# Up products over both input parts at once, and masks and positions of the twelve-head layers added on VectorE

## The edit

Four things change. (1) The high and the low part of the normalized input lie in one tile, and an up unit multiplies the high weights by both parts in one product of 512 columns, with the low weights by the high part after it in 256 columns. The two halves of the bank then hold partial sums: ScalarE copies the second half out, VectorE adds the first to it, and multiplies by the row scale as before. Each up unit takes two banks, with one set for each of the two units. The last up unit of a layer keeps the old form. (2) In layers 2 and 3 VectorE adds the causal mask (layer 2) or mask and slope times position (layer 3) as it moves the logits from PSUM to SBUF; row biases of layer 2 and the picked mask of layer 0 go in one product of 384 columns a head. (3) The low part of the first two tiles of a norm is formed before the last residual addition. (4) The very first unit's products are 240 columns wide in place of 128.

```diff
+    xn = at("xn", [P, 2, KT, T], R)
+    xn_high, xn_low = xn[:, 0, :, :], xn[:, 1, :, :]
...
+            def up(u, i, g, a_or_b):
+                wh, wl = w_views(u, 256)
+                for j in range(2):
+                    f, o = fill(("up", l, g, a_or_b, j), 2 * a_or_b + j, i, 2)
+                    if j == 0:
+                        fetched(u, i, 6)
+                    for k in range(KT):
+                        if i is None:
+                            normed(j, k)
+                        pe.matmul(o[:, :].rearrange("p (h t) -> p h t", h=2), wh[:, k, j * P:(j + 1) * P], xn[:, :, k, :],
+                                  start=k == 0, stop=False)
+                    for k in range(KT):
+                        last = pe.matmul(o[:, 0:T], wl[:, k, j * P:(j + 1) * P], xn_high[:, k, :], start=False, stop=k == KT - 1)
+                    last.then_inc(bank_full[f.bank], 1)
...
             g = GROUPS - 1
-            up(u, None, g, 0, 0)
-            up(u + 1, None, g, 0, 1)
+            up(u, None, g, 0)
+            up_narrow(u + 1, g)
...
                 for e in range(2):
                     h = 2 * p + e
                     r = slice(64 * e, 36 if e == 0 else ROWS)
-                    pe.matmul(o[e][:, c], sel_b[r, h:h + 1].broadcast_to([r.stop - r.start, P]), rows_b[r, 0:n],
-                              start=False, stop=False)
-                for e in range(2):
-                    last = pe.matmul(o[e][:, c.stop - P:c.stop], ident_b[:, :], causal_b[:, :], start=False, stop=True)
+                    pe.matmul(o[e][:, 0:3 * P], sel_b[r, h:h + 1].broadcast_to([r.stop - r.start, P]), rows_b[r, :],
+                              start=False, stop=True).then_inc(bank_full[LOGIT_BANK[j % 2] + e], 1)   # layer 2 only
...
-                        c = slice(80 * k, 80 * k + 128)
-                        last = split3(o[:, t * P:(t + 1) * P], xn_high[:, k, t * P:(t + 1) * P],
+                        c = slice(80 * k, 80 * k + 240)
+                        last = split3(o[:, t * T:t * T + 240], xn_high[:, k, t * P:(t + 1) * P],
...
                 high(a + 3, i)
+                for part in range(2 if g < GROUPS - 1 else 1):
+                    for j in range(2):
+                        f = FILLS["up", l, g, part, j].of(i)
+                        act.wait_ge(bank_full[f.bank], f.now)
+                        act.activation(up_half[:, 2 * part + j, :], psum[f.bank][:, T:2 * T], ACT.Copy).then_inc(half_ready, 1)
                 if g < GROUPS - 1:
                     high(a + 4, i)
...
                 low(a + 3, i)
-                if g < GROUPS - 1:
-                    low(a + 4, i)
...
-                for f, dst in ((fa, up_a), (fb, up_b)):
-                    dve.wait_ge(bank_full[f.bank], f.now)
-                    o = psum[f.bank][:, :].rearrange("p (j t) -> p j t", j=2)
-                    dve.tensor_tensor(dst[:, :, :], o, r, ALU.mult).then_inc(bank_empty[f.bank], 1)
+                for part, dst in ((0, up_a), (1, up_b)):
+                    for j in range(2):
+                        f = FILLS["up", l, g, part, j].of(i)
...
+                        dve.tensor_tensor(dst[:, j, :], psum[f.bank][:, 0:T], up_half[:, 2 * part + j, :],
+                                          ALU.add).then_inc(bank_empty[f.bank], 1)
...
+                    dve.tensor_tensor(dst[:, :, :], dst[:, :, :], r, ALU.mult).then_inc(up_ready, 1)
+                if g < GROUPS - 1:
+                    low(a + 4, i)
...
             for t, h in ((0, 0), (1, 0), (0, 1), (1, 1)):
+                if (t, h) == (1, 1):
+                    norm_low(n, xn_high, xn_low, gain, (0,))
...
+                            if l == 2:
+                                dve.tensor_tensor(masked, o[:, 0:3 * P], causal, ALU.add).then_inc(empty, 1)
+                            else:
+                                dve.scalar_tensor_tensor(masked, alibi, slope(2 * p + e), o[:, 0:3 * P],
+                                                         ALU.mult, ALU.add).then_inc(empty, 1)
```

More of the change, by code:

```diff
@@ L63, in constants @@
     put("anti", np.eye(P, dtype=np.float32)[::-1])
-    put("causal", np.where(r[:, None] >= r[None, :], 0, NEG).astype(np.float32))
+    past = np.where(r[:, None] >= r[None, :], 0, NEG).astype(np.float32)
+    causal = np.concatenate([past, np.zeros((P, P), np.float32), past], 1)
+    put("causal", causal)
     s = np.arange(T)
@@ L85, in constants, with slope, __init__ @@
     return c
+def slope(h):
+    return float(2.0 ** (-8.0 * np.float32(h + 1) / np.float32(S_HEADS)))
 class Fill:
-    def __init__(self, bank, before, i=None):
-        self.bank, self.before, self.i = bank, before, i
+    def __init__(self, bank, before, i=None, step=1):
+        self.bank, self.before, self.i, self.step = bank, before, i, step
     def of(self, i):
-        return Fill(self.bank, self.before, i)
+        return Fill(self.bank, self.before, i, self.step)
     @property
     def earlier(self):
-        return self.before if self.i is None else self.before + self.i
+        return self.before if self.i is None else self.i * self.step + self.before
     @property
     def now(self):
-        return self.before + 1 if self.i is None else self.i + (self.before + 1)
+        return self.before + 1 if self.i is None else self.i * self.step + (self.before + 1)
 def build(nc, A, out, scratch):
@@ L149, in tensor_c @@
         return const[:, CONST[name][0]:CONST[name][1]]
-    ident, anti, alibi, rowsel = (tensor_c(n) for n in ("ident", "anti", "alibi", "rowsel"))
+    ident, anti, alibi, causal, rowsel = (tensor_c(n) for n in ("ident", "anti", "alibi", "causal", "rowsel"))
     psum = [nc.alloc_psum_tensor(f"bank{b}", [P, 512], F) for b in range(8)]
@@ L490, in ffn, with up_narrow @@
             acc = []
[L492 to L495, removed]
+            def up(u, i, g, a_or_b):
[12 more added lines that the diff above has]
+                    last.then_inc(bank_full[f.bank], 1)
+                USED[u] = (bank_full[f.bank], f.before + 1, 2)
+            def up_narrow(u, g):
+                f, o = fill(("up", l, g, 1), 2)
+                fetched(u)
                 wh, wl = w_views(u, 256)
@@ L528, in down @@
                     USED[u] = (down_used, (GROUPS - 1) * l + g + 1, 2)
-            up(base, None, 0, 0, 0)
+            up(base, None, 0, 0)
             spread_rstd(n)
-            up(base + 1, None, 0, 0, 1)
-            up(base + 2, None, 1, 1, 0)
-            up(base + 3, None, 1, 1, 1)
+            up(base + 1, None, 0, 1)
+            up(base + 2, None, 1, 0)
+            up(base + 3, None, 1, 1)
             for b in range(4, 8):
@@ L567, in pair_logits @@
                     r = slice(e * 64, (e + 1) * 64)
-                    last = pe.matmul(o[e][:, c], q[r, p, t * P:(t + 1) * P], k[r, p, 0:n], start=True, stop=whole)
-                    if whole and t:
+                    last = pe.matmul(o[e][:, c], q[r, p, t * P:(t + 1) * P], k[r, p, 0:n], start=whole or t == 0,
+                                     stop=whole or (l == 3 and t == 1))
+                    if t and (whole or l == 3):
                         last.then_inc(bank_full[LOGIT_BANK[j % 2] + e], 1)
-                if whole:
-                    continue
+            if not whole and l == 2:
                 for e in range(2):
@@ L690, in dsa_logits @@
                     r = slice(e * 64, (e + 1) * 64)
-                    pe.matmul(o[e][:, c], ab_q[r, p, t * P:(t + 1) * P], ab_k[r, p, 0:n], start=True, stop=False)
+                    pe.matmul(o[e][:, c], ab_q[r, p, t * P:(t + 1) * P], ab_k[r, p, 0:n], start=t == 0, stop=False)
                 for e in range(2):
@@ L694, in dsa_logits @@
                         pe.matmul(o[e][:, c], anti_r[:, :], part[:, 2 * p + e, T - n:T], start=False, stop=False)
[L695 to L698, removed]
+            for e in range(2):
+                pe.matmul(o[e][:, 0:3 * P], ident_b[:, :], picked_b[:, :], start=False,
+                          stop=True).then_inc(bank_full[LOGIT_BANK[p % 2] + e], 1)
         def dsa_turned(p):
@@ L919, in _ @@
                     elif s == BEGIN[j]:
-                        if p == 0:
-                            pe.wait_ge(rows_ready, l - 1)
+                        if p == 0 and l == 2:
+                            pe.wait_ge(rows_ready, 1)
                         emptied(("q", l, p // 2))
@@ L1119, in group @@
                 if l < 2:
-                    for part, f, src, dst in ((0, fa, up_a, conv_a), (1, fb, up_b, conv_b2)):
+                    for part, src, dst in ((0, up_a, conv_a), (1, up_b, conv_b2)):
                         if part:
-                            act.wait_ge(bank_empty[f.bank], f.now)
+                            act.wait_ge(up_ready, 2 * n if i is None else i * 4 + 2 * n)
                         for j in range(2):
@@ L1431, in _ @@
                             act.wait_ge(neg_ready, h0 + 2 * j + e + 1)
```

(68 more changed lines are left out.)

59 lines of the change are left out of this document (25 added, 34 removed).

## What the kernel has to compute

```python
def conv_ffn(x, w_up, conv_w, conv_b, w_down):        # layers 0, 1
    h = x @ w_up
    hp = jnp.pad(h, ((0, 0), (CONV_WIDTH - 1, 0), (0, 0)))
    y = conv_b + conv_w[CONV_WIDTH - 1] * hp[:, CONV_WIDTH - 1:CONV_WIDTH - 1 + seq]
    for j in range(CONV_WIDTH - 1):
        y = y + conv_w[j] * hp[:, j:j + seq]
    a, b = jnp.split(y, 2, axis=-1)
    return (jax.nn.silu(a) * b) @ w_down

# layer 2 (fox_attention), F = cumsum(log f)
s = q @ k.T * scale + F[t] - F[s]; s = where(t >= s, s, NEG); softmax; @ v
# layer 3 (moba_attention; at 256 tokens one causal block)
s_own = q @ k.T * scale - slope[h] * (t - s); s_own = where(t >= s, s_own, NEG); softmax; @ v
# layers 2, 3
gu = hn @ w_gate_up[i]
h = h + (jax.nn.silu(gu[..., :D_FF_2]) * gu[..., D_FF_2:]) @ w_down[i]
```

## Where the time went without the edit

| | |
|---|---|
| median of 3 runs | 1341.65 us (1340.53 to 1342.06) |
| the profiled execution: own time, span | 1340.99 us, 1339.0 us |
| PE busy | 1310.8 us (98%), 9528 instructions |
| PEld busy | 1212.0 us (91%), 9528 |
| DVE busy | 911.8 us (68%), 1249 |
| ACT busy | 696.5 us (52%), 928 |
| granted TensorE clock, mean | 0.993 |
| granted clock, first of 40 slices | 8 tenths; all others 9 or more |
| HBM read | 221.02 MB, 166 GB/s over the span |
| chain that ended last | PE 85%, DVE 7%, ACT 4%, issue 2%, DMA 1% |

### One profiled run, no edit

One profiled execution on the slowest core, in us unless ns is written; L12 is line 12 of the kernel. 1 busy time (PEld: TensorE's weight loads), 2 busy tenths in 40 slices (PEclk: granted clock), 3 DMA queues, 4 the chain that ended last, 5 costly groups with the idle time before them and its releaser, 6 DMA issues.

```text
span 1339.0 us, 23489 instructions
## 1 busy us (share of the span) xinstructions
PE 1310.8 (98%) x9528; PEld 1212.0 (91%) x9528; DVE 911.8 (68%) x1249; ACT 696.5 (52%) x928; POOL 17.8 (1%) x34
## 2 busy tenths in 40 slices
PE   8999999999999999999999999999999999999998
PEld 7898899999899999999989887999999887999997
DVE  4786677777778876887777655755556654655555
ACT  5464654444778556644456655633335554533333
POOL 2000000000000001000000000000000000000000
PEclk8999999999999999999999999999999999999999
DMA  9643455555453347455546332655555434555551
GB/s 292 201 139 130 143 187 173 181 184 189 156 157 116 105 138 256 158 194 183 187 158 189 126 127 94 220 189 185 183 183 169 142 128 134 175 184 182 183 183 58
DMA packets 168920, 223.12 MB, mean 167 GB/s; under 512 B 5240, under 2 KB 150784, under 8 KB 168720
## 3 DMA queue, kind: packets, MB, share of 16 engines
q1 hardware_dynamic: 166480, 215.91, 49.1%
q0 software_dynamic: 1936, 5.54, 1.3%
q10 hardware_dynamic: 432, 0.64, 0.1%
HBM read 221.02 MB, written 1.06 MB: 166 GB/s over the span
## 4 chain that ended last, share of the span: by engine, by line
PE 85%; DVE 7%; ACT 4%; issue 2%; DMA 1%; DVEq 0%; ACTq 0%
PE bank L379 26%; PE bank L380 25%; PE bank L381 25%; DVE wlow L1480 2%; PE bank L811 2%; ACT whigh L1047 2%; PE bank L568 1%; PE bank L608 1%; DVE conv_b L1595 1%; PE bank L594 1%; DMA raw<-in_ffn_w_down 1%; ACT conv_a L1128 1%; PE bank L453 1%; DVE conv_a L1595 0%; PE bank L672 0%
## 5 line engine op out<-in xcount | busy, mean ns | idle before, releaser
L1480 DVE TENSOR_TENSOR wlow<-raw,whigh 128x2048 fp32r<-128x2048 f32 (+1 forms) x203 | 460.9, 2280 | 206.2 <-ACT whigh L1047 205.9
L379 PE MATMUL bank<-xn_high,whigh 128*128 128x256 f32 x1928 | 552.0, 286 | 3.8 <-ACT spread L1077 1.2
L1047 ACT ACTIVATE whigh<-raw 128x2048 fp32r<-128x2048 f32 x202 | 383.5, 1909 | 329.2 <-PE bank L381 323.7
L380 PE MATMUL bank<-xn_low,whigh 128*128 128x256 f32 x1928 | 547.3, 284 | 0.0
L381 PE MATMUL bank<-xn_high,wlow 128*128 128x256 f32 x1928 | 547.2, 284 | 0.0
L379 PEld LDWEIGHTS bank<-xn_high,whigh 128*128 128x128 f32 x1928 | 371.6, 193 | 11.2 <-issue 6.6
L380 PEld LDWEIGHTS bank<-xn_low,whigh 128*128 128x128 f32 x1928 | 371.6, 193 | 1.4
L381 PEld LDWEIGHTS bank<-xn_high,wlow 128*128 128x128 f32 x1928 | 371.5, 193 | 0.0
L379 PE MATMUL bank<-whigh,g_high 128*128 128x512 f32 x352 | 138.3, 393 | 4.0 <-DVE g_low L1612 3.6
L380 PE MATMUL bank<-wlow,g_high 128*128 128x512 f32 x352 | 137.4, 390 | 0.0
L381 PE MATMUL bank<-whigh,g_low 128*128 128x512 f32 x352 | 137.0, 389 | 0.0
(11 more groups left out here) (270 smaller groups left out, 1372.0 us busy)
## 6 DMA issues: line engine op xcount, KB each, us to landing
raw<-in_ffn_w_up SPq DMA_DIRECT2D x44, 1024.0 KB, 5.7
raw<-in_w_gate_up SPq DMA_DIRECT2D x44, 1024.0 KB, 5.1
raw<-in_ffn_w_down SPq DMA_DIRECT2D x22, 1024.0 KB, 5.0
raw<-in_w_down SPq DMA_DIRECT2D x22, 1024.0 KB, 4.9
raw<-in_c_w_in SPq DMA_DIRECT2D x16, 1024.0 KB, 5.5
raw<-in_ab_w_in SPq DMA_DIRECT2D x14, 1024.0 KB, 6.0
raw<-in_w_in_fox SPq DMA_DIRECT2D x10, 1024.0 KB, 5.5
raw<-in_w_in_moba SPq DMA_DIRECT2D x10, 1024.0 KB, 5.2
```

The source lines that it names most:

```text
L379: pe.matmul(o, lh, rh, start=start, stop=False)
L380: pe.matmul(o, lh, rl, start=False, stop=False)
L1047: act.activation(whigh[s][:, 0:w], raw[s][:, 0:w], ACT.Copy).then_inc(w_high, 1)
L1480: dve.tensor_tensor(wlow[s][:, 0:w], raw[s][:, 0:w], whigh[s][:, 0:w].bitcast(F), ALU.subtract).then_inc(w_low, 1)
```

## Expected

TensorE, by the pace at which products start, was taken to bound the kernel; 17 us for merges, 7 for masks and 3 for clock and joints, less 3 for softmax, made 24, shaded to 22: 1319.5 us, between 1311 and 1329.

## Measured

Faster: a run takes 1.7% less time than it did.

The changed kernel takes 1318.06 us (median of 4 runs, 1316.6 to 1319.9), against 1341.86 us for the kernel before (4 runs): a ratio of 0.9825, with a 95% interval of 0.9807 to 0.9843. That is 23.8 us less. The profiled execution took 1319.5 us, with a span of 1317.7 us and a mean granted clock of 0.995.

A forecast was written before the change was run, and what follows sets the result against it.

The forecast's parts named there:

- The size of one merge: Feed-forward up units: two narrow products merged into one wide save 0.0127 us; 1344 merges over 4 layers save 17 us.
- The earlier low part and the clock at the start: Joints between stages and the first unit: shorter joints and a clock kept up save 3 us together.
- The half on the joints: Joints between stages: forming the low part earlier shortens them, a share of 3 us not split further.
- The half on the clock: First unit: wider products may keep the clock up at the start, a share of 3 us not split further.
- Mask and bias products: Logits of layers 2 and 3: layer 3 loses all these products, layer 2 about half, saving some 7 us over twelve pairs.
- the longer way to the softmax: Logits: VectorE's mask additions delay the softmax scaling; TensorE may wait a few tenths a pair, 3 us back.
- VectorE may not keep up in the convolved layers: Convolved layers: if waits don't fit, TensorE waits over 1.1 us in each of 22 groups, giving 1345 us.

## Review

### Why the prediction was right, and where its terms were off

The time forecast was 1319.5 us, 22 us less than before; measured were 1318.06 us and 23.8 us less. The main cause is the one named: the kernel is bound by the pace at which TensorE starts products, and merging two products of 256 columns into one of 512 removes a fixed part of each, with the columns unchanged. Put alone into the kernel before, the wide products gave 14.0 us by the medians. With seven of eight of them split again in the changed kernel, and all else kept, 12.0 us came back.

The medians also hold differences of the granted clock. Executions at a mean clock of 0.998 can be set side by side: 1335.3 to 1335.9 us before, 1316.6 us after, 1323.47 us with the wide products alone, 1322.62 us with the masks put back on TensorE. So, to about 1 us, the wide products gave 12.2 us, the masks 6.0 us, both together 18.2 of the 19.0 us at one clock. The other 4.8 of the 23.8 us are clock.

- *The size of one merge, 0.0127 us, times 1344, is 17 us.* Right in kind, slightly large. Up units went from 5.76 to 5.58 us, 0.0115 us a merge, 15.5 us in all. The kernel with the wide products split again gives the same: 14 products more cost 0.16 us a unit. The Trainium skill, page "TensorE: Matmul & The Clock Gate", section "Wait — 56ns, not 53.3ns?", states a fixed cost of about 2.5 ns for each product at 2.4 GHz, on top of the columns. The traces agree that there is one, but in this stream it is four to five times as large (11.5 ns). Every product here loads its weights; whether that is the reason was not tested.
- *The earlier low part and the clock at the start together give 3 us, and the joints get shorter.* The half on the joints failed. A joint here is the stretch from the first transpose behind a stage to the end of the first up unit. The joints ahead of the four feed-forward layers became longer, 10.6 us where they were 10.0 us, although the unit in them is 0.18 us shorter. Some 0.8 us each were given back, 3.3 us of the 15.5 us, which leaves the 12.2 us. The cause is the order of the products in the first unit: eight wide ones in a row, each wanting a low part that comes 0.42 us after the last, and behind them eight narrow ones that need none. With the two kinds alternating in the first group the joints were 9.9 to 10.0 us, and the kernel took 1316.5 us. With the norm put back in its old order nothing changed that can be told (1318.47 us), so the early low part neither helped nor hurt. The half on the clock came out larger than the 3 us, but only part of it is shown to be the change's doing. In the profiled executions a fall to 1.2 GHz from 12.6 to 22.8 us shrank or went, and the second unit ended at 21.8 us in place of 26.0 us. With the first unit's products 128 columns wide again, it ended at 25.9 us in the profiled execution; two of the four executions took 1323.6 and 1324.1 us, and the other two 1318.1 us, as fast as the changed kernel. So the narrow products go with a long fall in most executions and not in all.
- *Mask and bias products are worth 7 us, and the longer way to the softmax takes 3 us back.* The net was 5.4 us by the medians and 6.0 us at one clock, not 4: with the masks back on TensorE the kernel took 1323.45 us. The 3 us were too much. VectorE is idle for 2.7 us, on average, before it takes a pair's logits, and TensorE's wait for the probabilities grew from 2.1 to 2.4 us only. Where TensorE goes on to the output projection of layers 2 and 3 its waits grew too, from 1.13 to 1.77 us and from 1.39 to 2.19 us, and ate what those two pairs had saved. The three together are about 1.7 us.
- *VectorE may not keep up in the convolved layers.* It kept up but for two groups. At the start of layer 1's feed-forward part two groups in a row took TensorE 17.5 and 17.7 us in place of 16.6 us, with waits for a weight split:

```profile
541.67 0.51 PE L386 MATMUL bank<-whigh,g_high 128*128 128x512 f32 x1 [0.41 <-DVE wlow L1507]
...
559.61 0.50 PE L386 MATMUL bank<-whigh,g_high 128*128 128x512 f32 x1 [0.72 <-DVE wlow L1507]
```

VectorE ran its groups there in 14.8 us (546.90 to 561.67 us, first addition to first addition), which is faster than TensorE's 16.6 us, and so caught up. From 591.72 us on both ran at 16.6 us.

That the forecast came within 1.5 us owes something to luck. The pace gave 1.5 us less than forecast and the joints took 3.3 us where they were to help. The masks gave about 2 us more than forecast, and 4.8 us came from a granted clock that differs between executions of one and the same kernel.

What is left, 0.8 us at one clock, is within the error. One small edit beside the four of the change lies in it: a weight split of layer 1's mixer comes at another place. A wait of 1.1 us for it, at 384 us before, is gone, and two others of 0.8 us together stand in its place. It was not run alone.

### What to carry to other kernels

- When a stream of products is bound by TensorE and its operands share weights, put them side by side in memory and make one product as wide as a bank: count the products that vanish, and take the saving for each from the start times of wide and narrow ones in the same trace. Extra copies and additions cost little here, as the other engines had idle time in the same stage; where VectorE was behind, at the start of layer 1's feed-forward part, TensorE lost some 2 us in two groups, and that stage gained 2.6 us where the other three gained 3.0 to 3.6 us.
- Such a merge makes the first product of a stage need both inputs at once. Where inputs arrive slower than products are made, alternate products that need the late operand with ones that do not.
- Small products of masks and biases between large ones are paid for on a TensorE-bound path. VectorE can add them where its timeline shows idle time just ahead of that step. Where TensorE waits right behind them, as in one pair of each layer here, nothing is saved.
- Set executions at the same granted clock side by side before a few microseconds are put down to a change: the kernel before alone ranged from 1335 to 1345 us, with a mean clock from 0.999 to 0.990.

### What was not expected of the hardware

- In the first unit, products of 128 columns and of 240 columns started at the same pace, about 0.112 us apart at full clock (eight from 10.89 to 11.78 us with 128, eight from 10.76 to 11.66 us with 240). At 1.2 GHz those of 128 columns started 0.213 us apart. So the columns did not set the pace of the narrow ones; what did was not isolated.
- The three profiled kernels with 128-column products at the start (the kernel before, the wide products alone, the first unit put back) all had 10.2 us at 1.2 GHz from about 12 us on; the five with 240 columns had none or 3.4 us there. In the first unit the products of both widths start at about the same times, so for this kernel the wider ones cost nothing, and they went with a clock that stayed up or fell for a third of the time.
- The width is not all there is to it. Of the 24 executions of those three kernels whose clock is known, six had a mean clock of 0.997 or more. That leaves no room for 10.2 us at half the clock, which alone takes the mean below 0.9965. The 21 executions of the five kernels with 240 columns had 0.995 or more. TensorE's idle time just ahead of the first unit differs as well. With 240 columns it was 1.2 and 2.0 us in the two profiled executions without a fall, and 2.6 to 2.9 us in the three with 3.4 us. With 128 columns it was 2.1 to 2.5 us, and the fall was 10.2 us all three times. What part the idle time has was not tested.
